# The last two modulations of a transformer's head, computed as columns from unsplit fp32 weights

## The diff under test

The eight chunks 12 to 19 (m = 4, then m = 3) are not split any more. Each 128x128 block of the raw fp32 weights is made stationary, and the two full-precision condition columns move through it: 16 fp32 matmuls a chunk, whose results are columns at once. VectorE adds the bias, which comes as two more vectors of `vector_cols`. The row copies, the two `mod_to_cols`, the two bias rows and the 8 splits on ScalarE and VectorE go. In TensorE's program the halves stand in much the same places, but the first pool gate now stands after the first half, and the third pool product directly after it.

```diff
+    NATIVE_MODS = (4, 3)
+    NATIVE = range(12, 20)
...
+    vectors += [(f"b0{m}", A["b_ada"][0, m * D:(m + 1) * D]) for m in NATIVE_MODS]
...
+        def native_half(m, ch):
+
+            for k_half in range(2):
+                n = chunk[0]
+                chunk[0] += 1
+                w.wait_ge(*at(f"loaded{n % RAW_SLOTS}", n))
+                part = raw[n % RAW_SLOTS][:, :].rearrange("p (k n) -> p k n", k=4)
+                bank_wait(ch)
+                for k in range(4):
+                    for b in range(4):
+                        step = mm(bank(ch)[:, 2 * b:2 * b + 2], part[:, k, b * P:(b + 1) * P], cond_full[:, k_half * 4 + k, :],
+                                  k_half + k + b == 0, k_half == 1 and k == 3)
+                step.then_inc(*mark("chunk_used", n))
+            ticks.also(("native_product", m, ch), ("chunk_used", n))
+            freed[ch] = ("mod_cols", 0, m) if ch else ("mod_half", m)
...
             gate("pool", 0, 2, 0)
             pool_product(0, 1)
-            half_modulation(0, 4, 0)
+            native_half(4, 0)
             gate("pool", 1, 2, 0)
-            half_modulation(0, 4, 1)
             pool_product(1, 0)
-            mod_to_cols(0, 4, 1)
+            native_half(4, 1)
             pool_product(1, 1)
-            half_modulation(0, 3, 0)
+            native_half(3, 0)
             to_cols("mlp0.0", x_rows, 4)
-            half_modulation(0, 3, 1)
-            mod_to_cols(0, 3, 0)
+            native_half(3, 1)
...
+                if c in NATIVE:
+                    continue
...
+        def native_cols(m, place, ch):
+            w.wait_ge(*at("native_product", m, ch))
+            w.wait_ge(*at("vector_cols", 1))
+            bias = view(column(f"b0{m}"), 4 * ch, [[1, 4], [0, 2]])
+            step = e.tensor_tensor(mod_cols[:, 0, place, 4 * ch:4 * ch + 4, :], bank(ch)[:, 0:8].rearrange("p (k n) -> p k n", n=2), bias, add)
+            step.then_inc(*(mark("mod_cols", 0, m) if ch else mark("mod_half", m)))
```

More of the change, by code:

```diff
@@ L86 @@
     "scalar_forgetting": ("forget_cols", "forget_steps"),
-    "vector_preparation": ("cond_steps", "cond_split", "sel_rows", "wp_lo", "diff_full0", "diff_full1", "bias_rows", "mod_cols", "pre_scale", "gate_gain", "cols_full", "diag_r", "diag", "diff_lo", "ple_lo", "ple_mixed"),
+    "vector_preparation": ("cond_steps", "cond_split", "sel_rows", "wp_lo", "diff_full0", "diff_full1", "bias_rows", "mod_cols", "mod_half", "pre_scale", "gate_gain", "cols_full", "diag_r", "diag", "diff_lo", "ple_lo", "ple_mixed"),
     "vector_layer1": ("rope_scaled", "rotate_swap", "rotate_cos", "rotated", "k1_rotated", "k1_ctx", "q1_rotated", "score1_top", "recip1"),
@@ L303, in _build, with split_before @@
         plan_rows(A["ple_gate_w_2"][i])
+    NATIVE_MODS = (4, 3)
+    NATIVE = range(12, 20)
+    def split_before(c):
+        c -= HI_SLOTS
+        while c in NATIVE:
+            c -= HI_SLOTS
+        return c
     WIDE_FROM, WIDE_TO = 20, 20 + 60
@@ L376, in _build @@
     COLS_AFTER = {4: (0, 0), 6: (1, 1), 8: (0, 3), 10: (1, 4)}
-    ROW_FREED = {(0, 2): ("mod_turned", 0, 1), (0, 4): ("mod_turned", 0, 0), (0, 3): ("gate_rows", "pool", 1), (0, 5): ("mod_turned", 0, 4),
-                 (1, 0): ("mod_turned", 0, 3), (1, 1): ("gate_rows", "mlp0", 1), (1, 3): ("mod_turned", 1, 0),
+    ROW_FREED = {(0, 2): ("mod_turned", 0, 1), (0, 5): ("mod_turned", 0, 0),
+                 (1, 0): ("gate_rows", "pool", 1), (1, 1): ("gate_rows", "mlp0", 1), (1, 3): ("mod_turned", 1, 0),
                  (1, 4): ("mod_turned", 1, 1), (1, 2): ("mod_turned", 1, 3), (1, 5): ("mod_turned", 1, 4)}
@@ L1217, in split_to @@
                 split[0] += 1
+                if c in NATIVE:
+                    continue
                 w.wait_ge(*at(f"loaded{c % RAW_SLOTS}", c))
                 if c >= HI_SLOTS:
-                    w.wait_ge(*at("chunk_used", c - HI_SLOTS))
+                    w.wait_ge(*at("chunk_used", split_before(c)))
                 act(hi[c % HI_SLOTS][:, :], raw[c % RAW_SLOTS][:, :], ACT.Copy).then_inc(*mark("chunk_hi", c))
@@ L1400, in layer0_mixer @@
             half_modulation(0, 2, 0, 1, used)
-            split_to(12)
             pool_squares(0)
-            split_to(13)
             pool_squares(1)
-            split_to(15)
-            half_modulation(0, 4, 1, 0, used)
             to_cols_squares("mlp0.0", x_rows, "pool", 0, full_scratch(SEQ, 0))
-            split_to(16)
             pool_squares(2)
-            half_modulation(0, 4, 1, 1, used)
-            split_to(17)
             pool_squares(3)
-            half_modulation(0, 3, 0, 0, used)
-            split_to(19)
+            split_to(20)
             w.wait_ge(*at("diag", "mlp0.0", 1))
             to_cols_squares("mlp0.1", ctx_rows, "pool", 2, full_scratch(SEQ, KT * SEQ))
-            split_to(20)
-            half_modulation(0, 3, 0, 1, used)
+            chunk[0] = 20
         def layer0_mlp():
@@ L1976, in layer0_mixer @@
             diff_lo(1)
-            split_to(12)
             pool_gain(0)
-            split_to(13)
             pool_tail(0)
-            split_to(15)
             pool_tail(1)
+            native_cols(4, 3, 0)
             pool_gain(1)
@@ L1985, in layer0_mixer @@
             pool_tail(2)
-            split_to(16)
-            mod_to_cols(0, 4, mod_cols[:, 0, 3, :, :])
+            native_cols(4, 3, 1)
             pre_scale(0, 3, 4, column("mlp0"))
-            split_to(17)
             pool_tail(3)
-            split_to(19)
+            native_cols(3, 2, 0)
             w.wait_ge(*at("cols_turned", "mlp0.0", 3))
@@ L1995, in layer0_mixer @@
             chunk[0] = 20
-            mod_to_cols(0, 3, mod_cols[:, 0, 2, :, :])
+            native_cols(3, 2, 1)
         def layer0_mlp():
@@ L2557, in gpsimd_program @@
         b_ada(0, 2, 0)
-        b_ada(0, 4, 1)
         w.wait_ge(*at("bias_rows"))
@@ L2562, in gpsimd_program @@
         tail("pool", 1)
-        b_ada(0, 3, 0)
         to_cols("mlp0.0")
```

## The program it belongs to

```python
def ada_mods(cond, w, b):
    m = (jax.nn.silu(cond) @ w + b)[..., None, :]      # (1024) @ (1024, 6*1024)
    return jnp.split(m, N_MOD, axis=-1)

def modulate(h, shift, scale):
    return h * (1.0 + scale) + shift

# layer i of the first stack
sh1, sc1, gt1, sh2, sc2, gt2 = ada_mods(c, w_ada[i], b_ada[i])         # m = 0, 1, 2, 3, 4, 5
...
x = x + gt1 * rms_norm(y_lat, g_mix_post[i])
m_lat = sq_relu_mlp(modulate(rms_norm(x, g_mlp_pre[i]), sh2, sc2), w_mlp_in[i], w_mlp_out[i])
```

## The kernel as it stood

| | before |
|---|---|
| time, median of 3 (lowest to highest) | 2349.42 us (2347.34 to 2350.73) |
| profiled execution: its own time, its span | 2359.48 us, 2357.7 us |
| TensorE busy, share of the span | 2231.2 us, 95% |
| VectorE, ScalarE busy | 1347.9 us (57%), 1133.1 us (48%) |
| TensorE in the chain that ended last | 61% of the span |
| half modulations, all of them: 128x512 by the stationary `hi` of the condition | 192 matmuls, 423 ns each |
| splits: ScalarE `hi`, VectorE `raw_split` | 1912 ns and 2290 ns a chunk |
| from 85 to 135 us, the longest single wait of TensorE on a split chunk | 8.3 us |
| from 85 to 135 us, the longest single wait of ScalarE on a chunk's DMA | 11.2 us |

### Its profile

One profiled execution on the slowest core, in us unless ns is written; L12 is line 12 of the kernel. 1 busy time (PEld: TensorE's weight loads), 2 busy tenths in 40 slices (PEclk: granted clock), 3 DMA queues, 4 the chain that ended last, 5 costly groups with the idle time before them and its releaser, 6 DMA issues.

```text
span 2357.7 us, 30675 instructions
## 1 busy us (share of the span) xinstructions
PE 2231.2 (95%) x12808; PEld 1899.0 (81%) x12808; DVE 1347.9 (57%) x1892; ACT 1133.1 (48%) x1657; POOL 137.6 (6%) x250
## 2 busy tenths in 40 slices
PE   6789999997798999999999999999999999989998
PEld 4467777876668988889988878998878998879987
DVE  4765445354465554766556765555576555566554
ACT  6564434243554434454445455444555444545443
POOL 2100000001100000010011000002000000000000
PEclk9799999998899999989999899999999999979999
DMA  9754445251414556336556404565525554615553
GB/s 332 189 177 162 152 152 179 90 196 54 172 36 144 182 193 198 126 113 194 180 183 195 149 5 139 183 191 175 193 95 161 179 196 163 211 62 179 181 194 107
DMA packets 222243, 375.19 MB, mean 159 GB/s; under 512 B 6970, under 2 KB 144490, under 8 KB 221978
## 3 DMA queue, kind: packets, MB, share of 16 engines
q1 hardware_dynamic: 216218, 354.56, 46.0%
q0 software_dynamic: 5888, 18.67, 3.0%
HBM read 370.03 MB, written 3.15 MB: 158 GB/s over the span
## 4 chain that ended last, share of the span: by engine, by line
PE 61%; DVE 5%; ACT 3%; issue 1%; POOL 0%; DVEq 0%; POOLq 0%; ACTq 0%
PE psum L475 60%; DVE raw_split L1807 1%; DVE work L2148 1%; ACT work L1541 1%; PE psum L549 0%; ACT hi L1221 0%; ACT square_out L1541 0%; PE psum L1138 0%; ACT hcols_split L1301 0%; ACT square_out L1241 0%; ACT work L1731 0%; DVE work L2207 0%; DVE square_out L2148 0%; PE psum L916 0%; DVE work L2209 0%
## 5 line engine op out<-in xcount | busy, mean ns | idle before, releaser
L1807 DVE TENSOR_TENSOR raw_split<-raw,hi 128x2048 fp32r<-128x2048 f32 x336 | 764.6, 2290 | 470.5 <-ACT hi L1221 470.1
L1221 ACT ACTIVATE hi<-raw 128x2048 fp32r<-128x2048 f32 x336 | 636.5, 1912 | 392.7 <-PE psum L475 250.3
L475 PE MATMUL psum<-hcols_split,hi 128*128 128x256 f32 (+1 forms) x4128 | 812.3, 297 | 4.8 <-DVE hcols_split L1861 4.7
L475 PEld LDWEIGHTS psum<-hcols_split,hi 128*128 128x128 f32 x4128 | 661.9, 192 | 29.2 <-issue 5.1
L475 PE MATMUL psum<-hcols_split,raw_split 128*128 128x256 f32 (+1 forms) x2064 | 611.3, 296 | 0.0
L475 PE MATMUL psum<-hi,work_split 128*128 128x512 f32 x1856 | 577.3, 390 | 1.1 <-ACT mods L1256 1.1
L475 PEld LDWEIGHTS psum<-hi,work_split 128*128 128x128 f32 x1856 | 348.5, 188 | 73.6 <-ACT mods L1256 1.6
L475 PEld LDWEIGHTS psum<-hcols_split,raw_split 128*128 128x128 f32 x2064 | 395.5, 192 | 9.6
L475 PE MATMUL psum<-raw_split,work_split 128*128 128x512 f32 x928 | 361.2, 389 | 0.0
L475 PE MATMUL psum<-hi,hcols_split 128*128 128x512 f32 (+1 forms) x960 | 302.0, 392 | 21.2 <-DVE raw_split L1807 7.7
L475 PEld LDWEIGHTS psum<-hi,hcols_split 128*128 128x128 f32 x960 | 181.9, 192 | 63.7 <-issue 17.8
(11 more groups left out here) (301 smaller groups left out, 1610.9 us busy)
## 6 DMA issues: line engine op xcount, KB each, us to landing
raw<-in_mlp_w SPq DMA_DIRECT2D x128, 1024.0 KB, 5.4
raw<-in_w_ada SPq DMA_DIRECT2D x48, 1024.0 KB, 6.2
raw<-in_w_mlp_in SPq DMA_DIRECT2D x32, 1024.0 KB, 5.6
raw<-in_w_mlp_out SPq DMA_DIRECT2D x32, 1024.0 KB, 5.0
raw<-in_da_w_in SPq DMA_DIRECT2D x24, 1024.0 KB, 5.3
raw<-in_ple_gate_w SPq DMA_DIRECT2D x16, 1024.0 KB, 4.9
raw<-in_fox_w_in SPq DMA_DIRECT2D x12, 1024.0 KB, 5.5
raw<-in_nsa_w_in SPq DMA_DIRECT2D x10, 1024.0 KB, 5.4
```

The source lines that it names most:

```text
L475: return e.matmul(out_, lhs, rhs, start=start, stop=stop, skip_group_check=True)
L1221: act(hi[c % HI_SLOTS][:, :], raw[c % RAW_SLOTS][:, :], ACT.Copy).then_inc(*mark("chunk_hi", c))
L1807: e.tensor_tensor(twin(r), r, h.bitcast(F32), subtract).then_inc(*mark("chunk_lo", c))
```

## Measured

Run time went up by 0.61%.

| | before | after |
|---|---|---|
| time, median of 8 (lowest to highest) | 2351.55 us (2347.34 to 2360.26) | 2368.58 us (2360.95 to 2369.88) |
| ratio, 95% interval | 1 | 1.0061 (1.0043 to 1.0078) |
| profiled execution: its own time, its span | 2359.48 us, 2357.7 us | 2369.4 us, 2367.5 us |
| start of the first MLP's columns: the last column copy or add on VectorE | 132.13 us | 144.00 us |

The kernel is slower by 0.6%, about 14 us by the ratio (0.0061 of 2351.55) and 17 us by the medians. The execution of before that was profiled took some 8 us more than the median, so the spans (9.8 us apart) understate the difference; the last experiment is about that.

A forecast was written before the change was run, and what follows sets the result against it. TensorE was taken to bound the program behind the head; from 83.5 us, halves 48, gate 2.5, pool products 9.5 and turn 5 end near 148.5, 16 us later: 2349.4 + 16 = 2365 us, range 2345 to 2374.

The forecast's parts named there:

- What bounds the program: Behind the head TensorE bounds, so the time moves with the first MLP's start, 132.13 us before; 16 us later forecast.
- The clock: In the native halves, two-column matmuls seem not to hold TensorE's clock up: from 2.4 GHz it falls to 1.2.
- each native half: Half a modulation's fp32 product on TensorE, 32 matmuls or 64 records: some 12 us; 7.6 at full clock, 15.2 at half.
- the turn of the rows: TensorE's turn of the rows, in the stretch from 83.5 us: 3.73 us at full clock, about 5 expected.
- four halves: The four native halves on TensorE, from 83.5 us to the first MLP: 48 us together.
- a gate: One gate on TensorE, in the stretch from 83.5 us to the first MLP: about 2.5 us.
- two pool products: Two pool products on TensorE, in the stretch from 83.5 us to the first MLP: about 9.5 us.
- The other side: Head's clock stays at 2.4 GHz: MLP starts near 127.7 us, time about 2345 us; chance of faster 0.14.

The follow-up runs named there:

- the last experiment: The kernel before, with no edit, profiled a second time: one execution of 2353.12 us, span 2351.3 us.

## Looking back

### Why the prediction was right

**The main cause.** With two columns moving through each 128x128 stationary block, TensorE's granted clock fell to 1.2 GHz, and the last modulations of the head cost TensorE more than the idle time that the change removed. Of the 60.65 us from the second pool product to the start of the MLP, TensorE was busy for 60.61, at a mean granted clock of 0.64; before, it was busy for 35.90 of 48.79. When the same blocks were multiplied with 128 columns instead of 2, the clock stayed at 1.00, the stretch took 40.2 us, and the kernel took 2344.64 us in place of 2368.58: faster than before the change, with more columns to compute.

**What bounds the program.** I said that the time moves with the start of the first MLP, since TensorE is full behind it. Shown: that start moved from 132.13 to 144.00 us, and from there to the end every profiled execution took 2063 to 2065 us, one stretch left out whose length went with its clock. Taking the splits and the row copies off ScalarE and VectorE (30.3 us less work from the second pool product to the start) ended TensorE's waits, 12.9 us in all, the longest of them (8.3 us) for a late chunk. TensorE's own work there grew by 24.7 us.

**The clock.** I read from `mod_to_cols` (8 matmuls of two columns, with a clock that fell right behind them) that each native half, 32 such matmuls on unsplit weights, would begin at 2.4 GHz, fall, and take some 12 us. All four began at 1.00 and fell to 0.50. They took 11.05, 10.57, 11.60 and 8.64 us, 41.9 together where I had 48; the last one, behind the turn of the rows, which moves 128 columns, kept 1.00 the longest. The Trainium skill (TensorE: Matmul & The Clock Gate, section "Part 1: The HAM clock gate") says that the clock is set "based on how busy the PE has been recently". By TensorE's busy time, as the profile counts it, the trace does not agree: busy throughout, it was granted 0.50 between 90 and 95 us, and with 128 columns, no busier, 1.00.

**The rest of the sum.** I had added four halves (48), a gate (2.5), two pool products (9.5) and the turn of the rows (5) to a start of the MLP at 148.5 us, 16 us later than before. The gate took 3.77 us, the pool products 9.95, the turn 5.92, and the start came at 144.0 us. So the head cost 11.9 us (11.1 against a second profile of before): the halves were too large by 6 us, the other terms too small by 2.6, and the rows overlap by 0.9. That the medians differ by 17 us, as if the sum had been exact, is partly luck. The sum put nothing behind the start of the MLP, but there the profiled execution of after lost 5.7 us against the second one of before, in the same 929 records of TensorE around the sparse attention layer (159.56 us at a granted clock of 0.95, 153.88 at 0.99); the first execution of before took 161.00 us for them, at 0.93. In the eight executions of after the time goes with the mean clock of the whole kernel: the five at 2368.5 to 2369.9 us had 0.960 to 0.962, the three at 2361.0 to 2365.6 us had 0.964 or 0.965. What sets the clock of that stretch stays open.

**The other side.** I gave 2345 us for a clock that stays at 2.4 GHz, and with 128 columns moved the kernel took 2344.64 us. The term that I had most wrong is the two pool products: 6.26 us at full clock, where I had 8. The four halves took 29.2 us (I had 30.5). The start came at 120.16 us and not 127.7, in part because the stretch began 3.4 us earlier in that execution than in the one of after. That the time still agreed is luck: that execution, too, took 159.54 us for the 929 records behind the head, where the second one of before took 153.88.

**What did not decide it.** With the old order of the half and the pool product the kernel took 2365.67 us, so the order is not the cause. With three quarters of the native matmuls left out it took 2339.47 us, and the MLP started at 120.11 us, behind a chunk's load and VectorE's program and no longer behind TensorE. So the waits bound that kernel and not the changed one. With 128 columns VectorE waited 3.48 us for TensorE's last product, so at most that much more was to be gained there.

### What to carry to other kernels

Price a matmul with a wide stationary and a narrow moving side by its weight loads, at both levels of the clock, and price its neighbours at the lower level too: with 2 columns the stretch was some 20 us longer than with 128, and the gate, the pool products and the turn in between lost about 8 of them. Before work is moved from an idle engine to TensorE, add up TensorE's busy time in that stretch: idle time removed counts only as far as no new work takes its place. Where such matmuls can't be avoided, repeating the moving columns is worth a trial, since it cost nothing at full clock; only 2 and 128 columns were tried here.

### What the runs showed of the hardware

An fp32 matmul shows as two records here.

- 64 times as many moving columns cost no time: at full clock a record of an fp32 matmul with a 128x128 stationary block took 0.115 us with 2 columns (1.84 us for 16, the last half of the kernel with a quarter of the matmuls) and 0.114 us with 128 (7.31 us for 64). At half clock a record with 2 columns took 0.216 us (13.81 us for 64).
- A TensorE that is busy without a gap can be granted 0.50: with the second half of m = 4 moved to right behind the gate, the window from 95 to 110 us shows 0.50, at 15.00 us busy of 15.
- The same 929 TensorE records around the sparse attention layer took 161.00 us at a mean granted clock of 0.93 in one execution and 153.88 us at 0.99 in another of one and the same kernel, whose times were 6.4 us apart.
